# Five split slots and six raw slots in a weight-streaming transformer kernel, with later splits at a stage's entry

### What does this kernel compute?

```python
def first_block(x, c, ...):
    cond = jax.nn.silu(c)
    for i in range(2):
        sh1, sc1, g1, sh2, sc2, g2 = jnp.split(cond @ ada_w[i] + ada_b[i], 6, axis=-1)
        h = modulate(rmsnorm(x, norm_g[i, 0]), sh1, sc1)
        y = mla_mixer(h, ...) if i == 0 else mamba2_mixer(h, ...)
        x = x + g1[:, None, :] * y
        h = modulate(rmsnorm(x, norm_g[i, 1]), sh2, sc2)
        y = swiglu(h, ...) if i == 0 else moe_swiglu(h, ...)     # FF = 2816; 8 experts, top 2
        x = x + g2[:, None, :] * y
    return rmsnorm(x, final_norm)

def second_block(x, ...):
    for l in range(2):
        x = x + 0.5 * _swiglu(_rms(x, ffn1_norm[l]), ffn1_wg[l], ffn1_wu[l], ffn1_wd[l])
        h = _rms(x, mix_norm[l])
        (q_a, g_a, ...) = _split_cols(h @ w_in[l])
        merged = sigmoid(gate_a) * (_nsa(...) @ w_branch_nsa[l]) + sigmoid(gate_b) * (_moba(...) @ w_branch_moba[l])
        x = x + merged @ w_out[l]
        x = x + 0.5 * _swiglu(_rms(x, ffn2_norm[l]), ffn2_wg[l], ffn2_wu[l], ffn2_wd[l])
    return _rms(x, final_norm)
```

### What was edited?

- 6 raw slots and 5 split slots instead of 7 and 4. The split slots are larger, so `ARENA` shrinks by 1024 elements per partition; the buffers `M` (state-space mixer), `W` (sparse mixer), `spare` and `crow` move to other places.
- At the start, 3 tiles instead of 2 are split ahead of the transposes; from there on the splits stand one tile further ahead in the order of ScalarE and VectorE.
- `enter_dve`: no low part is made between the two row tiles' norms. With `by_rows` all 4 come after the transposed pieces; otherwise one comes after the first piece and 3 at the end. The state-space mixer and the experts use `by_rows` too.
- Between the blocks both row tiles are added first, and then both are normed, ahead of the next stage's own norms.
- All 56 dot tiles numbered 10 to 23 (four each) travel in the first feed-forward; the last 12 of them were in the state-space mixer's z gemm.
- The sparse mixer's small compression tiles come one or a few tiles later in the stream.

```diff
@@ -17,10 +17,10 @@
 FF = 2816
-NRAW = 7
-NSPLIT = 4
+NRAW = 6
+NSPLIT = 5
 SLOTW = 1024
-ARENA = 20480
+ARENA = 19456
 EPS = 1e-6
@@ -546,12 +546,11 @@
-    def enter_act(self, a, st, x_ready, earlier=lambda a, tt: None):
+    def enter_act(self, a, st, x_ready, earlier=lambda a: None):
         self.warm_act(a)
-        earlier(a, 0)
+        earlier(a)
         self.stats_act(a, st, 0, x_ready)
         self.W.hi(a, 2)
-        earlier(a, 1)
         self.xT_act(a, st, 0, 0)
@@ -561,16 +560,17 @@
+
         add(v, 0)
         norm(v, 0)
-        self.W.low(v)
         add(v, 1)
         self.xT_dve(v, st, 0, 0)
-        self.W.low(v)
+        if not by_rows:
+            self.W.low(v)
         norm(v, 1)
         for tt, h in (((1, 0), (0, 1)) if by_rows else ((0, 1), (1, 0))) + ((1, 1),):
             self.xT_dve(v, st, tt, h)
-        self.W.low(v, 2)
+        self.W.low(v, 4 if by_rows else 3)
@@ -1207,7 +1207,7 @@
             a.e.activation(self.cs[i], self.r0, ACT.Sin).then_inc(*a.up(c.ac, ("angle", i)))
-        K.W.hi(a, 2)
+        K.W.hi(a, NSPLIT - 2)
         for key, b, tt, k0, hi, lo in self.x_pieces():
@@ -1248,7 +1248,7 @@
         self.start.shift_dve(v)
-        K.W.low(v, 2)
+        K.W.low(v, NSPLIT - 2)
         for key, b, tt, k0, hi, lo in self.x_pieces():
@@ -1366,14 +1366,12 @@
-        out = []
-        for j in range(11):
-            up, dots = self.up_tiles(j), self.K.dot_tiles(10 + j) if self.first else []
-            if j and dots:
-                up = sum(([d, x] for d, x in zip(dots, up)), [])
-            else:
-                up += dots
-            out.append(up + (self.down_tiles((2 * j - 2, 2 * j - 1)) if j else []))
+        out = [self.up_tiles(j) + (self.down_tiles((2 * j - 2, 2 * j - 1)) if j else []) for j in range(11)]
+        if self.first:
+            dots = sum((self.K.dot_tiles(n) for n in range(10, 24)), [])
+            out[0] += dots[:6]
+            for j in range(1, 11):
+                out[j] = sum(([d, x] for d, x in zip(dots[5 * j + 1:], out[j][:5])), []) + out[j][5:]
         out[-1] += self.down_tiles((20, 21))
@@ -1466,7 +1464,7 @@
-    def act(self, a, x_ready, earlier=lambda a, tt: None):
+    def act(self, a, x_ready, earlier=lambda a: None):
         K, c = self.K, self.K.c
@@ -1518,10 +1516,10 @@
         self.K = K
-        R = K.carve(zs=4096, xb=6144, xtm=4096, xdt=4096, L=1024, M=1024)
+        R = K.carve(zs=4096, xb=6144, xtm=4096, xdt=4096, L=1024)
         self.zs, self.xtm, self.xdt = (two(R[n]) for n in ("zs", "xtm", "xdt"))
         self.xb = R["xb"].rearrange("p (c t) -> p c t", c=24)
-        self.Lb, self.Mb = R["L"], R["M"]
+        self.Lb, self.Mb = R["L"], K.hTlf[:, 0:1024]
         self.ub = [self.Lb[:, 0:259], self.Lb[:, 259:518]]
@@ -1542,9 +1540,8 @@
         w = self.K.A["ssm_w_in"][0]
-        z, dots = gemm_tiles("z", w, 8, 0, 2048), sum((self.K.dot_tiles(n) for n in (21, 22, 23)), [])
         return (gemm_tiles("dt", w, 8, 5120, 5152) + sum((self.conv_tiles(j) for j in range(12)), [])
-                + z[:4] + sum(([d, x] for d, x in zip(dots, z[4:])), []))
+                + gemm_tiles("z", w, 8, 0, 2048))
@@ -1901,7 +1898,7 @@
         K, c, dv = self.K, self.K.c, self.K.c.dv
-        K.enter_dve(v, "m1", add, lambda v, tt: K.norm_mod_dve(v, "m1", xn_used, tt))
+        K.enter_dve(v, "m1", add, lambda v, tt: K.norm_mod_dve(v, "m1", xn_used, tt), by_rows=True)
         K.split_dve(v, 8, 5120, 5152, 0)
@@ -2262,8 +2259,8 @@
         self.lgT = self.R["tmp"][0:8, 0:S]
-        self.spare = (K.AR[:, 13824:15872].rearrange("p (s n) -> p s n", s=2),
-                      K.ARR[:, 15872:19968].rearrange("p (s a n) -> p s a n", s=2, a=2))
+        self.spare = (K.hTf.rearrange("p (s n) -> p s n", s=2),
+                      K.ARR[:, 13824:17920].rearrange("p (s a n) -> p s a n", s=2, a=2))
@@ -2404,7 +2401,7 @@
                           ALU.subtract).then_inc(*v.up(dv, "router_parts"))
-        K.enter_dve(v, "m2", add, lambda v, tt: K.norm_mod_dve(v, "m2", xn_used, tt))
+        K.enter_dve(v, "m2", add, lambda v, tt: K.norm_mod_dve(v, "m2", xn_used, tt), by_rows=True)
         v.wait_ge(*c.pe.val(("mw", 512, 1)))
@@ -2443,7 +2440,7 @@
         self.K, self.l, self.st = K, l, ("mix", l)
-        R = K.carve(z=2 * ZW, qaT=1024, qbT=1024, kbT=1024, ksT=512, kwT=512, fl=960, cmp=256, O=2048, W=1536, tmp=1536,
+        R = K.carve(z=2 * ZW, qaT=1024, qbT=1024, kbT=1024, ksT=512, kwT=512, fl=960, cmp=256, O=2048, tmp=1536,
                     pc=256)
@@ -2474,7 +2471,7 @@
                   None, False) for h in range(8)]
-        self.att = Heads(K, (self.st, "att"), jobs, K.low_r, R["W"], (3, 4, 5, 6))
+        self.att = Heads(K, (self.st, "att"), jobs, K.low_r, K.modf[:, 0:1536], (3, 4, 5, 6))
@@ -2494,8 +2491,9 @@
         t = [self.chunk_tiles(i) for i in range(10)]
-        t[2] = t[2][:1] + self.cmp_tiles(0) + t[2][1:3] + self.cmp_last(0) + t[2][3:] + self.cmp_tiles(1)
-        t[3] = t[3][:2] + self.cmp_last(1) + t[3][2:]
+        t[2] = t[2][:2] + self.cmp_tiles(0) + t[2][2:]
+        t[3] = t[3][:2] + self.cmp_last(0) + t[3][2:3] + self.cmp_tiles(1) + t[3][3:]
+        t[4] = t[4][:1] + self.cmp_last(1) + t[4][1:]
         return (sum(t, []) + gemm_tiles(self.key("ya"), A["w_branch_nsa_2"][l], 4, 0, D)
@@ -3201,15 +3199,19 @@
         x_ready = lambda q, tt, h: q.wait_ge(*K.c.dv.val(("mid", "xn", tt, h)))
-        earlier = lambda a, tt: K.stats_act(a, "mid", tt, lambda q, tt, h: q.wait_ge(*K.c.dv.val(("moe", "X", tt))))
+        earlier = self.mid_act
         for f1, mix, f2 in self.layers:
             f1.act(a, x_ready, earlier)
             mix.act(a, f1.x_ready)
             f2.act(a, mix.x_ready)
-            x_ready, earlier = f2.x_ready, lambda a, tt: None
+            x_ready, earlier = f2.x_ready, lambda a: None
         K.warm_act(a)
         for tt in range(2):
             K.stats_act(a, "end", tt, x_ready)
+
+    def mid_act(self, a):
+        for tt in range(2):
+            self.K.stats_act(a, "mid", tt, lambda q, tt, h: q.wait_ge(*self.K.c.dv.val(("moe", "X", tt))))
@@ -3218,7 +3220,8 @@
         self.moe.dve(v, self.mamba.add_dve, ("m1", "T", 1, 4))
-        used, add = ("gather", 7, 4), self.mid_dve
+        used, add = ("gather", 7, 4), lambda v, tt: None
+        self.mid_dve(v)
         for l, (f1, mix, f2) in enumerate(self.layers):
@@ -3228,10 +3231,12 @@
-    def mid_dve(self, v, tt):
-
-        self.moe.add_dve(v, tt)
-        self.K.norm_dve(v, "mid", 7, self.K.X, ("gather", 7, 4), tt)
+    def mid_dve(self, v):
+
+        for tt in range(2):
+            self.moe.add_dve(v, tt)
+        for tt in range(2):
+            self.K.norm_dve(v, "mid", 7, self.K.X, ("gather", 7, 4), tt)
```

More of the change, by code:

```diff
@@ L340, in __init__ @@
         self.hT = tuple(view(n, n, 8 * S, F32R).rearrange("p (k t) -> p k t", k=8) for n in ("hTh", "hTl"))
-        self.hTf = view("hTf", "hTh", 8 * S)
+        self.hTf, self.hTlf = view("hTf", "hTh", 8 * S), view("hTlf", "hTl", 8 * S)
         self.modf = view("mod", "mod", 3 * D)
@@ L346, in __init__ @@
         self.ARR = view("arenar", "arena", ARENA, F32R)
-        self.crow = self.AR[:, 19456:20480]
+        self.crow = self.AR[:, 15872:16896]
         self.sm = view("small", "small", 1760)
```

### What does the profiler show before the change?

How to read it: one execution, slowest core, us unless ns; L and a number is a source line. 1 busy time by engine, 2 the same in 40 slices (tenths; PEclk the granted TensorE clock), 3 DMA queues, 4 the chain that set the end, 5 groups by cost and what they waited for, 6 DMA issues and landing times.

```text
span 2890.5 us, 38963 instructions
## 1 busy us (share of the span) xinstructions
PE 2678.1 (93%) x15384; PEld 2317.8 (80%) x15384; DVE 1982.6 (69%) x2853; ACT 1551.8 (54%) x2238; POOL 29.1 (1%) x40
## 2 busy tenths in 40 slices
PE   7689989977999999999996998997999998998998
PEld 4678979756888888888885997786998997786898
DVE  3768778985898889889895555655555555555555
ACT  2444434543777777777774443463444444464444
POOL 0000000020000000000000000000000000000000
PEclk9889998988999999999998998999999999899999
DMA  8538964713899999999994663433665664433463
GB/s 270 180 113 309 311 192 139 263 38 116 297 360 351 335 342 367 334 336 359 351 352 130 190 187 125 128 102 109 185 187 164 187 184 138 134 94 118 152 185 115
DMA packets 349599, 616.34 MB, mean 213 GB/s; under 512 B 20705, under 2 KB 174881, under 8 KB 349409
## 3 DMA queue, kind: packets, MB, share of 16 engines
q1 hardware_dynamic: 346402, 603.35, 62.4%
q0 software_dynamic: 1872, 5.99, 0.7%
q10 hardware_dynamic: 1136, 4.44, 0.4%
HBM read 612.66 MB, written 1.05 MB: 212 GB/s over the span
## 4 chain that ended last, share of the span: by engine, by line
PE 84%; DVE 9%; ACT 4%; issue 2%; DMA 1%; DVEq 0%; ACTq 0%; SPq 0%
PE pb L286 25%; PE pb L287 24%; PE pb L288 24%; PE pb L292 8%; DVE parts L260 2%; PE pb L408 2%; ACT parts L245 1%; PE pb L2611 1%; PE pb L2157 1%; DMA raw<-in_w_in 1%; DVE hTl L421 1%; DMA X<-in_x 0%; ACT pb L478 0%; DVE xn L497 0%; DVE raw L625 0%
## 5 line engine op out<-in xcount | busy, mean ns | idle before, releaser
L260 DVE TENSOR_TENSOR parts<-raw,parts 128x1024 fp32r<-128x1024 f32 (+2 forms) x1051 | 1265.8, 1217 | 632.3 <-ACT parts L245 594.6
L245 ACT ACTIVATE parts<-raw 128x1024 fp32r<-128x1024 f32 (+2 forms) x1051 | 1102.5, 1054 | 832.7 <-PE pb L288 755.0
L286 PE MATMUL pb<-parts,arenar 128*128 128x512 f32 (+2 forms) x1696 | 665.9, 393 | 13.3 <-DVE arenar L421 4.6
L287 PE MATMUL pb<-parts,arenar 128*128 128x512 f32 (+2 forms) x1696 | 648.4, 382 | 0.0
L288 PE MATMUL pb<-parts,arenar 128*128 128x512 f32 (+2 forms) x1696 | 647.9, 382 | 0.0
L286 PE MATMUL pb<-hTh,parts 128*128 128x256 f32 x1952 | 558.4, 286 | 3.2 <-DVE hTl L421 3.0
L287 PE MATMUL pb<-hTl,parts 128*128 128x256 f32 x1952 | 556.8, 285 | 0.0
L288 PE MATMUL pb<-hTh,parts 128*128 128x256 f32 x1952 | 556.6, 285 | 0.0
L286 PEld LDWEIGHTS pb<-hTh,parts 128*128 128x128 f32 x1952 | 379.6, 194 | 7.9 <-issue 4.9
L286 PEld LDWEIGHTS pb<-parts,arenar 128*128 128x128 f32 x1696 | 320.7, 189 | 78.0 <-issue 15.8
L287 PEld LDWEIGHTS pb<-hTl,parts 128*128 128x128 f32 x1952 | 379.5, 194 | 1.8
(11 more groups left out here) (275 smaller groups left out, 1887.5 us busy)
## 6 DMA issues: line engine op xcount, KB each, us to landing
raw<-in_moe_w_gate SPq DMA_DIRECT2D x176, 512.0 KB, 5.3
raw<-in_moe_w_up SPq DMA_DIRECT2D x176, 512.0 KB, 5.3
raw<-in_moe_w_down SPq DMA_DIRECT2D x176, 512.0 KB, 5.3
raw<-in_ffn_wg SPq DMA_DIRECT2D x88, 512.0 KB, 4.2
raw<-in_ffn_wu SPq DMA_DIRECT2D x88, 512.0 KB, 3.8
raw<-in_ffn_wd SPq DMA_DIRECT2D x88, 512.0 KB, 4.3
raw<-in_ada_wT SPq DMA_DIRECT2D x80, 512.0 KB, 5.0
raw<-in_w_in SPq DMA_DIRECT2D x72, 512.0 KB, 3.8
```

Source lines behind the costliest of these rows:

```text
L245: a.e.activation(self.part(t, 0), self.slot(t), ACT.Copy).then_inc(*a.up(self.c.hi, t.m))
L260: v.e.tensor_tensor(self.part(t, 1), self.slot(t), self.part(t, 0).bitcast(F32), ALU.subtract).then_inc(*v.up(self.c.lo, t.m))
L286: e.matmul(o, a[0], b[0], start=start, stop=False, skip_group_check=True)
L287: e.matmul(o, a[0], b[1], start=False, stop=False, skip_group_check=True)
```

### What were the times without the change?

| | before |
|---|---|
| time, median of 3 runs | 2888.2 us |
| the profiled execution's own time / its span | 2892.4 / 2890.5 us |
| PE (TensorE matmul) busy | 2678.1 us, 93% |
| DVE (VectorE) busy | 1982.6 us, 69% |
| ACT (ScalarE) busy | 1551.8 us, 54% |
| L260 DVE low part, x1051 | 1265.8 us, 1217 ns each |
| L245 ACT high part, x1051 | 1102.5 us, 1054 ns each |
| mean granted TensorE clock, as a share of full speed | 0.955 |
| 250 to 560 us (most of the first feed-forward and the state-space mixer's first gemms): PE / DVE busy, DMA share | 295.58 / 251.94 us, 0.71 |
| 830 to 1560 us (experts): PE / DVE busy, DMA share | 702.23 / 645.85 us, 0.93 |

### Faster or slower?

Run time went down by 0.89%.

The kernel after takes 2862.6 us (median, 2857.2 to 2863.4) against 2888.0 us before: a ratio of 0.9911, 95% interval [0.9899, 0.9923], or 25.4 us less.

What follows compares the result with a forecast made beforehand. TensorE, busy 93% of the span, was taken to bound the kernel, idling mostly at stage entries. The terms 3.6 + 6.4 + 4.9 - 3.2 = 11.7 us gave 2877 us, range 2864 to 2888 us.

Steps and rivals of the forecast that it cites:

- waits for split tiles: TensorE's waits, 9.8 us in all: five slots and splits one tile further ahead save half, 4.9 us.
- Between the blocks: Two low parts and a second pass of ScalarE's squares leave the chain between the blocks: 3.6 us saved.
- The other entries: Eight other stage entries, low parts no longer between the norms: 0.8 us saved at each, 6.4 us.
- The losses: One more low part at the start, 1.2 us, and twelve more first feed-forward dot tiles, some 2 us: 3.2 us.
- The experts: Experts' stage, 730 us: raw and split slots together stay eleven, so its time was expected unchanged.
- The rival: Experts: six raw slots no longer cover transfers; 2% longer, 14.6 us, about 2891 us; slower by over 0.2%: 0.11.

Runs made afterwards that it cites:

- without its orders: Kernel after with the entries' order of low parts, the state-space mixer's and experts' order of pieces, and the norms between the blocks as before: 2875.2 us, ratio 0.9967.
- the eight-slot kernel: Kernel after's buffers and dot tiles, with eight raw and four split slots, the orders and compression tiles' place of before: 2878.5 us, ratio 0.9958 to the kernel before.

### Why was the prediction wrong?

The direction was right, the size was not: 11.2 us faster was forecast and 25.4 us were measured, 1.4 us beyond the fast end of the range (2864 us). The main cause: the sum behind the forecast, 11.7 us, had no term for the new place of the sparse mixers' compression tiles in the stream of loads. Done alone in the kernel before, that edit brought 0.9940 [0.9921, 0.9959], about 17 us; in the whole change its two stretches became 9.4 us shorter, which by itself takes the forecast of 2877 us to 2867.6 us. The second step that failed is a size: TensorE's waits for split tiles were put at 4.9 us, and the three closing gemms in which they stood became 11.9 us shorter.

The parts don't add up to the 25.4 us. The whole change brought 0.9911 [0.9899, 0.9923]; without its slots the kernel took 2873.3 us and without its orders 2875.2 us, neither faster than with the compression tiles alone moved (2867.1 us). The kernel after with these tiles at their old place was not run, so their share of the whole is known from the stretches alone.

- **The missing term.** The forecast summed up entries, split waits, the start and the dot tiles, and passed over the moved compression tiles, though the diff showed them. Before, a load queued behind them stood for 14.3 us until TensorE had used the first one, and ScalarE, waiting for the weight tile of a held load, also held back the compression's own activation. With the tiles moved alone, ScalarE's 18.0 us of waits for landings in the first compression went, and the two stretches became 9.4 and 9.5 us shorter. No sign of it stood among TensorE's waits, which named only small arena tiles, 2 us each, with the cause two engines away; but the chain of waits before did hold a landing of 4.67 us in that stretch.
- **Half of it given back.** In the whole change the same stretches gained only 4.4 and 5.0 us. With the tiles moved and seven or six raw slots they gained 7.8 to 9.7 us, without a wait for landings, as long as there were four split slots. With six raw and five split slots ScalarE waits 8.9 us again; the low part that VectorE makes after it comes late, and with it VectorE's next copy for the compression, for which TensorE waits 1.5 us. Of the 5.0 us lost in layer 0, 56.9 against 51.9 us, 1.6 us are idle time and the rest is busy time at a lower clock, 0.85 against 0.90. That ScalarE asks for the held load sooner because it runs one tile further ahead fits this, but it is argued: with the orders put back its wait was 3.1 us only, and the stretch was no shorter (56.4 us).
- **Waits for split tiles, forecast at 4.9 us.** The mechanism was right, the size was not: the closing gemms of the state-space and both sparse mixers gained 4.3 + 3.3 + 4.3 = 11.9 us. Each took its last four tiles together, which fills four slots, so the last tile could only be split once TensorE had left the tile before. Taking three together, at four slots, removed the same waits and made the gemms 4.3, 3.5 and 4.7 us shorter, but the entries behind them longer, and the kernel only 5.0 us faster. The forecast counted half of the 9.8 us of waits and no clock. In the state-space output gemm 2.56 us of idle went, and 1.8 us more of busy time as the clock rose from 0.96 to 1.00; but two kernels that kept the 2.56 us of idle had a clock of 1.00 there too, and a stretch behind it that was 2.3 us longer, so the clock's part of such a gain can move to the next stretch.
- **Between the blocks, forecast at 3.6 us:** 3.5 us measured. By the chains 24.30 us became 20.05 us, 4.25 us less, so the removed pieces could be added up to within a microsecond.
- **The other entries, forecast at 6.4 us:** 7.6 us over seven of them, from -3.0 to +0.6 us; so right in the sum, not entry by entry. With the orders put back, between the blocks included, the kernel took 2875.2 us. These orders need the fifth slot: with the slots put back TensorE waited 30.7 us for low parts instead of 3.7, and the kernel took 2873.3 us. The forecast also held that TensorE's idle time lies mostly at the entries, in waits for normed rows; these were 61.7 of 212.4 us.
- **The losses, forecast at 3.2 us:** 8.6 us, 3.0 us at the start and 5.6 us in the first feed-forward. There the twelve more dot tiles cost 2.6 us with seven raw and four split slots (and the new orders), and 1.2 us with eight and four (and the old ones); six raw and four split slots with the old dot tiles cost nothing. Only the new slots and the new dot tiles together cost 5.6 us, and how they share it was not separated. The state-space convolution and z gemms, which some of those dot tiles left, gained 2.8 us, also without a term; with the same dot tiles and four split slots they gained nothing (92.9 us).
- **The experts, forecast unchanged:** 760.8 and 761.3 us. The rival, a feed of transfers that six slots cannot keep up, did not happen there.

Only a part of the gain is idle time: 19.0 us of the profiled span's 29.0. The rest is busy time of the same matmuls, at a mean clock of 0.957 instead of 0.955, and the kernel before varies as much from one execution to the next. In these traces the granted clock fell from 2.4 to 1.2 GHz about TensorE's idle times and came back some time after it worked again: between the blocks, before, it was 0.50 from 1535 to 1555 us, in which TensorE was busy for 2.0 us, 0.73 in the next 10 us, in which it was busy for 9.2 us, and 1.00 after that. The Trainium skill's "TensorE: Matmul & The Clock Gate" (Part 1: The HAM clock gate) says the same of the gate's two levels. The Trainium skill's figure there of under 1% of a typical kernel span is for the ramp at a kernel's start. With idle times at every entry, as in this kernel, some 94 us were lost to the clock before and 85 us after, about 3% of the span, an estimate from the busy time and the granted clock of slices of 1 us.

What stays open is how the 12.6 us of the orders divide between fewer idle microseconds and a clock that happened to be higher, how much of the eight-slot kernel's gain is clock alone, and whether any part of the change made the last feed-forward's closing gemm 1.3 us shorter. The attention of layer 1 became 1.5 us shorter by its clock alone, 0.99 instead of 0.97.

### What carries over to other kernels?

A tile that is held in a ring until a late use stops every load queued behind it, and then the in-order engine that waits for such a load holds back its other work: look for it in that engine's waits and in the queue's, and place the tile in the stream so that the tile one turn of the ring later isn't needed before it is freed. Count how many slots a group takes at once; if the group fills the ring, a smaller group removes the wait as a further slot does. Don't price an idle time of TensorE by a fixed factor: in the kernel after, the closing gemms and the compressions became shorter by 1.2 to 2.8 times the idle time that they lost, the stretch between the blocks by 0.8 times.

### What did the runs show of the hardware?

The same work between the blocks, with idle times of 27.8, 27.8, 27.8 and 28.1 us, took 46.97, 47.02, 47.07 and 50.91 us in four kernels with the same order of instructions there: the one before, the one with the compression tiles moved, the one with three closing tiles, and the one with the tiles moved and six raw slots. The first three had a granted clock of 0.71 in it, the last 0.60. So a stretch behind an idle time can move by 4 us with no change of its own, as much as most of the terms above; the idle time and the clock of a stretch have to be read apart before its length is put down to an edit. The state-space output gemm shows it too: with the same 2.56 us of idle it took 40.80 us at a clock of 0.96 in the kernel before, and 39.21 us at 1.00 in the one with the compression tiles moved, where the next stretch took 72.98 instead of 70.69 us, at 0.84 instead of 0.88.
